# The SSD's step-size arithmetic in pieces behind six tiles, and the cached memory keys turned inside the memory value tiles

### What does this kernel compute?

```
dt = jax.nn.softplus(dt.astype(f32) + dt_bias.astype(f32))
a = -jnp.exp(a_log.astype(f32))
da = dt * a
cum = jnp.cumsum(dac, axis=-1)          # within blocks of 128 tokens
```

```
k = rmsnorm((hm @ wk).reshape(bsz, mlen, MEM_HEADS, MEM_HEAD_DIM), k_norm)
v = (hm @ wv).reshape(bsz, mlen, MEM_HEADS, MEM_HEAD_DIM)
q = rmsnorm((h @ wq).reshape(bsz, t, MEM_HEADS, MEM_HEAD_DIM), q_norm)
s = jnp.einsum('bthd,bmhd->bhtm', q, mk) * (MEM_HEAD_DIM ** -0.5)
p = jax.nn.softmax(s, axis=-1)
o = jnp.einsum('bhtm,bmhd->bthd', p, mv)
```

### What was edited?

Two things are done. In the odd layer the piece `dve_sums` is cut in four: the error behind tile 2, the reciprocal behind tile 3, the corrected logarithm, step size and decay (`dve_step`) behind tile 4, the running sums behind tile 5. The exponential goes behind tile 6 on ACT and `dve_block_decay` behind tile 7 on DVE. In both layers the 16 groups of key turns leave `Cross`: four groups go into each memory value tile on PE (ahead of parts 1, 3, 5 and 7), with their copies on ACT and DVE behind the tile before. They use banks 1 and 3, which the value tiles leave free, so the first group waits until the last query tile is out. `Cross` begins with the scores of block 0 and the turn of the prompt's values, and the samples' scores go ahead of the turn of block 0.

```diff
@@ Cross
     def pe_keys(self, pe, i):
         if i == 0:
             pe.wait_ge(k.keys_here.s, 128 * (self.l + 1))
+            pe.wait_ge(k.tile_out.s, self.queries_out)
         self.pe_ring(pe, i)
...
-                last = pe.transpose(ps[:, 5 + a, 256 * h + s * P:256 * h + s * P + P],
+                last = pe.transpose(ps[:, 1 + 2 * a, 256 * h + s * P:256 * h + s * P + P],
...
     def pe(self, pe):
         self.pe_scores(pe, 0)
-        for i in range(8):
-            self.pe_keys(pe, i)
-        self.pe_scores(pe, 1)
-        for i in range(8, 12):
-            self.pe_keys(pe, i)
-        self.pe_turn(pe, 0)
-        for i in range(12, 16):
-            self.pe_keys(pe, i)
         for s in range(2):
             self.pe_memory(pe, s)
+        self.pe_scores(pe, 1)
+        self.pe_sample_scores(pe)
+        self.pe_turn(pe, 0)
         self.pe_scores(pe, 2)
         self.pe_values(pe, 0)
-        self.pe_sample_scores(pe)
         self.pe_turn(pe, 1)
...
     def act(self, act):
-        for i in range(0, 4, 2):
-            self.act_keys(act, i)
-        self.act_exps(act, 0)
-        for i in range(4, 8, 2):
-            self.act_keys(act, i)
-        self.act_exps(act, 1)
-        for i in range(8, 12, 2):
-            self.act_keys(act, i)
-        self.act_turned(act, 0)
-        for i in range(12, 16, 2):
-            self.act_keys(act, i)
         self.ring_copied(act, 16)
         act.activation(m.v_tok[:, 0, :], ps[:, 5, :], ACT.Copy).then_inc(self.ring_act.s, 1)
+        self.act_exps(act, 0)
+        self.act_exps(act, 1)
+        self.act_turned(act, 0)
@@ cross_layer
     follow(tiles, first, None, cross.load_keys)
+    cross.queries_out = len(k.tiles) + first + 4
+    for i in range(16):
+        t, kk = first + 4 + i // 4, 2 * (i % 4) + 1
+        inside(tiles, t, kk, lambda pe, i=i: cross.pe_keys(pe, i))
+        if i % 2:
+            follow(tiles, t - 1, lambda dve, n, i=i: cross.dve_keys(dve, i))
+        else:
+            follow(tiles, t - 1, None, lambda act, n, i=i: cross.act_keys(act, i))
     follow(tiles, first + 7, None, cross.load_values)
@@ odd_projection
-    follow(tiles, 2, gates.dve_sums, gates.act_ecum)
-    follow(tiles, 3, gates.dve_block_decay)
+    follow(tiles, 2, gates.dve_error)
+    follow(tiles, 3, gates.dve_inverse)
+    follow(tiles, 4, gates.dve_step)
+    follow(tiles, 5, gates.dve_sums)
+    follow(tiles, 6, None, gates.act_ecum)
+    follow(tiles, 7, gates.dve_block_decay)
```

More of the change, by code:

```diff
@@ L1335, in dve_corrected @@
         k.dve_link(dve.tensor_tensor(l, l, w, ALU.add))
[L1337 to L1340, removed]
 class EvenGates:
@@ L1968, in dve_keys @@
         self.ring_copied(dve, i)
-        dve.tensor_copy(self.m.kc[i // 2][:, :, 256:512], self.k.ps[:, 6, :].rearrange("p (h q) -> p h q", h=2))\
+        dve.tensor_copy(self.m.kc[i // 2][:, :, 256:512], self.k.ps[:, 3, :].rearrange("p (h q) -> p h q", h=2))\
            .then_inc(self.ring_dve.s, 1)
@@ L2007, in dve @@
         self.dve_sample_queries(dve)
-        for i in range(1, 8, 2):
-            self.dve_keys(dve, i)
+        self.ring_copied(dve, 17)
+        dve.tensor_copy(self.m.v_tok[:, 1, :], self.k.ps[:, 6, :]).then_inc(self.ring_dve.s, 1)
         self.dve_max(dve, 1)
         self.dve_probs(dve, 0)
[L2012 to L2015, removed]
+        self.dve_sample_max(dve)
         self.dve_max(dve, 2)
@@ L2018, in dve @@
         self.dve_out(dve, 0)
-        self.dve_sample_max(dve)
         self.dve_max(dve, 3)
@@ L2051, in act_keys @@
         self.ring_copied(act, i)
-        act.activation(self.m.kc[i // 2][:, :, 0:256], self.k.ps[:, 5, :].rearrange("p (h q) -> p h q", h=2), ACT.Copy)\
+        act.activation(self.m.kc[i // 2][:, :, 0:256], self.k.ps[:, 1, :].rearrange("p (h q) -> p h q", h=2), ACT.Copy)\
            .then_inc(self.ring_act.s, 1)
@@ L2056, in act @@
         k, m, ps, l = self.k, self.m, self.k.ps, self.l
-        for i in range(0, 4, 2):
-            self.act_keys(act, i)
-        self.act_exps(act, 0)
-        for i in range(4, 8, 2):
-            self.act_keys(act, i)
-        self.act_exps(act, 1)
-        for i in range(8, 12, 2):
-            self.act_keys(act, i)
-        self.act_turned(act, 0)
-        for i in range(12, 16, 2):
-            self.act_keys(act, i)
         self.ring_copied(act, 16)
         act.activation(m.v_tok[:, 0, :], ps[:, 5, :], ACT.Copy).then_inc(self.ring_act.s, 1)
+        self.act_exps(act, 0)
+        self.act_exps(act, 1)
+        self.act_turned(act, 0)
+        act.wait_ge(self.s_max.s, l + 1)
+        act.activation(self.ss[:, :], ps[:, 7, 0:MEM], ACT.Exp, scale=P ** -0.5, bias=self.snm[:, :],
+                       accum_out=self.sden[:, :]).then_inc(self.s_exps.s, 1)
         self.act_exps(act, 2)
@@ L2072, in act @@
         self.act_exps(act, 3)
-        act.wait_ge(self.s_max.s, l + 1)
-        act.activation(self.ss[:, :], ps[:, 7, 0:MEM], ACT.Exp, scale=P ** -0.5, bias=self.snm[:, :],
-                       accum_out=self.sden[:, :]).then_inc(self.s_exps.s, 1)
         act.wait_ge(self.ring_dve.s, 9 * (l + 1))
@@ L2366, in act_log, with dve_error, dve_inverse, dve_step @@
         self.log1p.act_log(act)
-    def dve_sums(self, dve, n):
+    def dve_error(self, dve, n):
+        self.log1p.dve_error(dve)
+    def dve_inverse(self, dve, n):
+        self.log1p.dve_inverse(dve)
+    def dve_step(self, dve, n):
         k, x, w = self.k, self.x[:, :], self.w[:, :]
-        self.log1p.dve_result(dve)
+        self.log1p.dve_corrected(dve)
         k.dve_link(dve.scalar_tensor_tensor(k.dt[:, :], x, 0.0, self.l[:, :], ALU.max, ALU.add))
@@ L2374, in dve_sums @@
         k.dve_link(dve.tensor_scalar(x, k.dt[:, :], self.a[:, :], -1.0, ALU.mult, ALU.mult))
+    def dve_sums(self, dve, n):
+        k, x, w = self.k, self.x[:, :], self.w[:, :]
         for b in range(NBLK):
```

### What does the profiler show before the change?

The page is one execution under the profiler, slowest core; times in us unless marked ns, Lnnn a source line. Parts: engine busy times, 40 slices in busy tenths (PEclk is TensorE's granted clock), DMA queues, the critical chain, the costliest instruction groups (busy, mean ns, idle before and its releaser), DMA issues. The chain is left out here.

```text
span 1927.9 us, 31534 instructions
## 1 busy us (share of the span) xinstructions
PE 1737.3 (90%) x13521; PEld 1629.4 (85%) x13521; DVE 839.8 (44%) x1259; ACT 612.2 (32%) x1047; POOL 590.8 (31%) x260
## 2 busy tenths in 40 slices
PE   6999886987899999999999997765997899999998
PEld 5888555986899999999999887544996799999998
DVE  4775285525522122136884433668553542121211
ACT  3344203333433222232332222245343343231312
POOL 1322001440344444443433221011442144444442
PEclk9999577998999999999999999778998999999999
DMA  4222211361333333332332211353253133333332
GB/s 123 69 74 63 55 25 44 106 212 55 104 89 98 88 96 91 89 98 68 84 81 58 64 45 37 93 153 109 77 175 131 38 106 89 93 94 89 99 88 88
DMA packets 294588, 170.64 MB, mean 89 GB/s; under 512 B 18863, under 2 KB 281183, under 8 KB 294298
## 3 DMA queue, kind: packets, MB, share of 16 engines
q1 hardware_dynamic: 253016, 123.85, 23.0%
q10 hardware_dynamic: 41434, 44.79, 7.4%
HBM read 155.91 MB, written 13.84 MB: 88 GB/s over the span
## 5 line engine op out<-in xcount | busy, mean ns | idle before, releaser
L453 POOL TENSOR_TENSOR w_lo<-w_raw,w_hi 128x1024 fp32r<-128x1024 f32 (+2 forms) x256 | 590.5, 2307 | 1320.1 <-ACT w_hi L442 1320.0
L382 PE MATMUL banks<-xn_hi,w_hi 128*128 128x260 f32 (+1 forms) x1920 | 559.6, 291 | 11.3 <-POOL w_lo L453 6.1
L384 PE MATMUL banks<-xn_hi,w_lo 128*128 128x260 f32 (+1 forms) x1920 | 546.3, 285 | 0.0
L383 PE MATMUL banks<-xn_lo,w_hi 128*128 128x260 f32 (+1 forms) x1920 | 545.4, 284 | 0.0
L442 ACT ACTIVATE w_hi<-w_raw 128x1024 fp32r<-128x1024 f32 (+2 forms) x256 | 252.8, 988 | 889.3 <-PE banks L384 833.8
L382 PEld LDWEIGHTS banks<-xn_hi,w_hi 128*128 128x128 f32 (+1 forms) x1920 | 362.5, 189 | 22.2 <-issue 14.6
L383 PEld LDWEIGHTS banks<-xn_lo,w_hi 128*128 128x128 f32 (+1 forms) x1920 | 362.4, 189 | 2.2 <-issue 1.0
L384 PEld LDWEIGHTS banks<-xn_hi,w_lo 128*128 128x128 f32 (+1 forms) x1920 | 362.5, 189 | 0.7
L382 PE MATMUL banks<-hid_hi,w_hi 128*128 128x260 f32 x1024 | 289.8, 283 | 0.0
L384 PE MATMUL banks<-hid_hi,w_lo 128*128 128x260 f32 x1024 | 289.4, 283 | 0.0
L383 PE MATMUL banks<-hid_lo,w_hi 128*128 128x260 f32 x1024 | 288.5, 282 | 0.0
(11 more groups left out here) (490 smaller groups left out, 2592.3 us busy)
## 6 DMA issues: line engine op xcount, KB each, us to landing
w_raw<-in_ffn_w SPq DMA_DIRECT2D x128, 512.0 KB, 4.0
w_raw<-in_odd_w_in SPq DMA_DIRECT2D x36, 512.0 KB, 3.8
kc<-in_cache_mem_k ACTq DMA_DIRECT2D x16, 512.0 KB, 7.6
vc<-in_cache_mem_v ACTq DMA_DIRECT2D x16, 512.0 KB, 8.7
w_raw<-in_even_w_in SPq DMA_DIRECT2D x14, 512.0 KB, 3.7
w_raw<-in_odd_w_out SPq DMA_DIRECT2D x24, 256.0 KB, 2.8
w_raw<-in_mem_wk SPq DMA_DIRECT2D x8, 512.0 KB, 3.8
w_raw<-in_mem_wq SPq DMA_DIRECT2D x8, 512.0 KB, 3.8
```

What stands on the lines that cost most here:

```text
L382: pe.matmul(out, hi[:, kk, 0:m], r, start=kk == 0, stop=False)
L383: pe.matmul(out, hi[:, kk, 0:m], q, start=False, stop=False)
L384: last = pe.matmul(out, lo[:, kk, 0:m], r, start=False, stop=kk == nk - 1)
L453: pool.tensor_tensor(k.w_lo[n % RING][:, view[0], view[1]], k.w_raw[n % RING][:, view[0], view[1]], k.w_hi[n % RING][:, view[0], view[1]]. ...
```

### How fast was the old version?

| | |
|---|---|
| median of three runs | 1939.67 us (1938.02 to 1940.78) |
| the profiled execution | 1929.71 us, its span 1927.9 us |
| mean granted TensorE clock | 0.935 |
| busy in the span: PE, DVE, ACT, POOL | 1737.3, 839.8, 612.2, 590.8 us |
| `Cross`, layer 0: first scores to the first matmul behind the stage | 430.15 to 488.52 us |
| `Cross`, layer 1: the same | about 1464.3 to 1522.49 us |
| PE waiting for the weights of tile 5 of the odd projection | 6.08 us, up to 920.15 us |

### What happened to the run time?

New time over old: 0.984, so faster.

| | before | changed |
|---|---|---|
| median of four runs each | 1938.85 us (1937.73 to 1940.78) | 1907.39 us (1903.24 to 1909.09) |
| the profiled execution | 1929.71 us, span 1927.9 | 1908.52 us, span 1906.7 |
| mean granted clock in it | 0.935 | 0.937 |

The changed kernel takes 0.984 of the time (95% interval 0.9825 to 0.9856), 31.5 us less. Forecast were 23.3 less and 1916 us, with a range from 1907 to 1924: the direction was right, and the time lies 0.4 us inside the range's lower edge. The profiled spans differ by 21.2 us only, which needs an answer of its own (first experiments).

A forecast was written before the change was run, and what follows sets the result against it. PE was taken as nearly always full, with time to gain only in the two Cross stages and the odd projection's start. The terms -8.9 - 30.2 + 15.8 = -23.3 us took 1939.67 to 1916, range 1907 to 1924.

The forecast's parts named there:

- The step-size pieces: Odd projection: PE's stop before tile 5 goes, gaining 8.9 us, 6.1 of it the stop and 2.8 the clock.
- The lateness: Odd projection: DVE gets 2 to 3 us late behind tile 5; about 5 us would cost nothing.
- The value tiles: Key turns inside the memory value tiles lose 8.5 + 1.0 - 1.65 = 7.9 us a layer, 15.8 for both.
- the last tiles' 0.56: Upper bound for a group of turns, from the kernel's last tiles; 0.53 taken, 16 groups 8.5 us a layer.
- The wait for the square: Ahead of the second value tile PE stands 1.0 us, as key copies precede root and square on ACT.
- The vanished waits: Value tiles: about 1.65 us a layer of old waiting for weights and records' tails goes.
- the groups' handoff: Value tiles: groups of turns should not wait for copies; rival of 0.3 to 0.4 each gives 1927, chance 0.09.
- `Cross`: Without key turns, the chain ahead of the samples' turn takes 26.6 for 41.7 us: 15.1 saved per layer.
- Scores of block 1: In Cross, taken as 3.4 us, between 1.9 at full clock and 3.75 at the lower clock.
- the tail of 16.7: Cross from the turn of the samples' probabilities on: lists unchanged, so its 16.7 us is kept.
- shorter still: Rival: Cross saves 3 us more a layer, clock staying up, turns at 0.45: 1907; below 1910 had chance 0.11.
- The rule that spoke against it: Turns don't count as PE activity, so value tiles could run at 1.2 GHz; slower outcome 1956 us, chance 0.04.

The follow-up runs named there:

- first experiments: Both kernels rerun unedited, and each half alone against the kernel before: step-size pieces 0.995 of its time, key turns and new Cross order 0.9891.
- after_again: The changed kernel, unedited, run and traced a second time: 1904.64 us against 1937.69 for the kernel before, 0.982.

### Why the prediction came out as it did

**The step-size pieces: right in mechanism and size.** No wait at 914, tiles 5.74 apart, clock 1.00. On PE, from the copy of the history to the end of tile 6, 31.1 us became 22.2, the 8.9 forecast. What the prediction did not see is that DVE's pieces run longer with POOL, set free, beside them: L1335 took 2.78 for 0.69, the scans 3.53 for 1.36. The lateness stayed at 1.4 us all the same (2 to 3 were foreseen), because the pieces were spread; in one piece it stops PE for 5.3.

**The value tiles: right, each part a little off.** From the sum at 414.40 to 435.83 (440.35 less 4.52) are 21.4 us, 7.1 more than before, where 7.9 were forecast. A group cost 0.44 (1.15 less 0.71 for six matmuls), not 0.53: the last tiles' 0.56 was the wrong row to lean on, four turns at 0.45 the right one. The wait for the square was foreseen at 1.0 and measured at 0.97. The vanished waits were 16 x 0.44 + 0.97 - 7.07 = 0.9, not 1.65. The clock did not fall, and the groups' handoff held.

**`Cross`: the mechanism right, the clock term mis-sized.** Two terms were off: "Scores of block 1 [...] I take 3.4", and the tail of 16.7 "which I keep". In layer 1 the scores took 3.16, and the chain to the samples' turn 1485.18 - 1458.87 = 26.3, the 26.6 of the prediction. In layer 0 they took 1.99 and the chain 24.7. The tail took 16.9 and 15.5 us in this trace, 14.0 and 15.4 in `after_again`: 15.4 in the mean, 1.2 less than forecast, which is half of what `Cross` came out shorter. Its list is unchanged, but the wait ahead of it is 1.54 for 2.74, and the turn behind the samples' takes 1.04 in all four passes, where three of the four of before have 1.85 to 1.92. Layer 0 before, then changed:

```profile
472.26 1.91 PE L1835 MATMUL banks<-const,xa_s 128*128 128x128 f32 x8
```

```profile
465.31 1.04 PE L1831 MATMUL banks<-const,xa_s 128*128 128x128 f32 x8
```

The four passes through `Cross` in the two traces took 41.6, 41.8, 38.7 and 41.7, in the mean 40.9 for a forecast of 43.3; the two traces of before have 58.4, 58.3, 57.0 and 57.6. So a layer saves 16.9, not 15.1. What differs between the passes is the scores of block 1 and one or two products of the tail at the lower level: the tail's two products in layer 0 of the first trace of the changed kernel took 3.78 and 4.83, and in `after_again`:

```profile
465.18 2.05 PE L1845 MATMUL banks<-xa_pt,mem_v_tok 128*128 128x128 f32 x16 [1.18 <-ACT xa_pt L2033]
467.16 3.70 PE L1902 MATMUL banks<-vc,xs_p 128*32 128x128 f32 x128
```

The wait ahead of them is 1.18 in both. The rival "shorter still" had this mechanism, the clock staying up, and turns at 0.45; the measured time lies in its part, below 1910, which had a chance of 0.11.

**The sum.** 8.9 + 2 x 16.9 - 2 x 7.1 = 28.5, beside 28.8 by the table, for 23.3 forecast. Of the 5.2 more, 3.6 are `Cross` and 1.6 the value tiles. The remaining 3 to 4 us of the measured 31.5 and 33 are not located, as told above. That the time fell inside the range owes something to luck: it did so by 0.4 us, and the 1904.64 of `after_again` lies under it.

**The rule that spoke against it.** The rows decide against a fall of the clock: 1.00 in value tiles with 16 and with 32 turns, and a rise to 1.00 where idle turns filled a wait that, left empty, kept 0.50. A rise over turns alone stands in the earlier trace rows. The Trainium skill, TensorE: Matmul & The Clock Gate, Part 4: PE-mode transpose, says that turns do not count as PE's activity in the same way; in these rows they kept the clock up and raised it.

### What carries over to other kernels?

Work taken out of a stage that is bound by hand-overs is worth its place in the chain, and the clock behind a wait is part of that worth: put other ready work into the longest wait, as the samples' scores here. When a wait of one engine is removed, look at which engine then works beside which, since a piece of DVE's took four times as long here when POOL no longer stood still. Compare two kernels by the stretches that the change touches, in two traces each, since the untouched rest varied by a quarter of the gain.

### What was not expected of the hardware?

**DVE beside POOL.** In the changed kernel L1335 (two inputs of 16x520) took 2.78 us from 909.85 to 912.63, and POOL's low part ran from 909.46 to 912.08:

```profile
909.46 2.62 POOL L453 TENSOR_TENSOR w_lo<-w_raw,w_hi 128x1024 fp32r<-128x1024 f32 x1 [3.35 <-ACT w_hi L442]
909.85 2.78 DVE L1335 TENSOR_TENSOR dt_l<-dt_l,dt_w 16x520 f32<-16x520 f32 x1
```

Before, with POOL idle, it took 0.69:

```profile
911.13 0.69 DVE L1335 TENSOR_TENSOR dt_l<-dt_l,dt_w 16x520 f32<-16x520 f32 x1
```

The Trainium skill, SBUF — State Buffer, Who interferes with whom, says that a DVE instruction with two SBUF inputs contends with a GpSimd instruction that reads SBUF, and that the pair of ports they share is an exclusive lock. These rows agree: L1335 ends 0.55 us behind POOL's instruction, not much less than it takes alone.

**The same program, another clock.** Products in `Cross` of layer 0 took 2.05 or 3.78 us and 3.70 or 4.83 in two executions of one kernel behind the same wait of 1.18. PE's rows before that wait agree too, from the first scores on: 24.7 us to the samples' turn in both, and no row differs by more than 0.02. So neither the wait nor PE's work in the stage decides it; what does is not shown.
